# ScalarE scales the conditional sections of MLA, and TensorE sums the second section of the first norm

### What is the reference?

```python
mod = jax.nn.silu(c) @ w_ada[l] + b_ada[l]          # 1024 x 6144 weights, six sections of 1024 columns
shift1, scale1, gate1, shift2, scale2, gate2 = jnp.split(mod, 6, axis=-1)
h = rms_norm(x, norm1_g[l]) * (1.0 + scale1[:, None, :]) + shift1[:, None, :]
z = h @ w_in[l]
c_q, c_kv, k_pe, dq, dk, dv = jnp.split(z, offsets, axis=-1)
...
mla_out = mla_attention(q_nope, q_pe, k_nope, k_pe, v_mla)   # 4 heads, 8 query blocks of 128 each
d_out = diff_attention(dq[..., 0, :], dq[..., 1, :], dk[..., 0, :], dk[..., 1, :], dv, lam)
...
x = x + gate1[:, None, :] * mix
h2 = rms_norm(x, norm2_g[l]) * (1.0 + scale2[:, None, :]) + shift2[:, None, :]
```

### Which lines change?

In MLA, GpSimd handles four sections in place of three, and ScalarE does the scaling of each piece at the end of each of the 32 steps; GpSimd keeps the additions, the bias row, and the transfers. The differential attention's GpSimd part has no section left. In the first stage, the second section goes to TensorE: each of its eight pieces is multiplied, as stationary tile, by a column of the condition, in eight one-column matmuls, and VectorE adds the eight results per column. The loads begin with two tiles of x, the lambda rows move to SP's queue, the latent weights are loaded in eight transfers, and ScalarE touches the square-root function once ahead of the first tile.

```diff
@@ diff_attention, GpSimd: the loop over narrow_rows, in quarters of one section, is removed
-                for t in range(pieces):
...
-                    elif k < KD:
-                        pool.tensor_scalar(row, row, cond[:, k:k + 1], None, ALU.mult).then_inc(part_scaled, 1)
-                        pool.wait_ge(part_scaled, (KD - 1) * u + k)
-                        pool.tensor_tensor(narrow[:], narrow[:], row, ALU.add).then_inc(step, 1)
...
@@ diff_attention, SyncE
+                for n in range(2):
+                    sp.dma_start(x_rows[:, n, :], x_v[n]).then_inc(x_in[n], 16)
                 sp.dma_start(g.ident[:], a["const_ident"]).then_inc(ident_in, 16)
...
-                for n in range(NT):
+                for n in range(2, NT):
                     sp.dma_start(x_rows[:, n, :], x_v[n]).then_inc(x_in[n], 16)
...
-                sp.dma_start(lat_raw_w[:], win[:, :, 0:4 * P]).then_inc(lat_w_in, 16)
+                for k in range(KD):
+                    sp.dma_start(lat_raw_w[:, k, :], win[:, k, 0:4 * P]).then_inc(x_in[k], 16)
@@ diff_attention, TensorE
-                def section(i):
-                    pe.wait_ge(part, KD * (i + 1))
-                    sum_columns(pe, pcol[:, i * KD:(i + 1) * KD], acc[:, i, :], g.ones).then_inc(pcol_done, 1)
+                def section_piece(t):
+                    pe.wait_ge(sec_in[t], 32)
+                    for j in range(KD):
+                        o = pe.matmul(pcols[:, t * KD + j:t * KD + j + 1], sec[:, t, j * P:(j + 1) * P], g.cond[:, 0, t:t + 1], start=True, stop=True)
+                    o.then_inc(pcol_done, 1)
...
-                section(0)
-                section(1)
+                pe.wait_ge(part, KD)
+                sum_columns(pe, pcol, acc, g.ones).then_inc(pcol_done, 1)
+                pe.wait_ge(c_ready, 1)
+                for t in range(KD):
+                    section_piece(t)
                 latents()
@@ diff_attention, ScalarE
                 act.wait_ge(rows_clear, 2)
+                act.activation(little[:, 4, 5:6], g.eps[:], ACT.Sqrt)
                 square(0)
@@ diff_attention, VectorE
-                for t in range(KD, 2 * KD):
-                    add_section(t)
-                dve.wait_ge(pcol_done, 2)
+                dve.wait_ge(pcol_done, 1)
                 dve.wait_ge(vec_ready, 1)
-                dve.tensor_tensor(g.mod[:, 0, :], pcol, g.col["first_b"], ALU.add).then_inc(mod_ready, 1)
+                dve.tensor_tensor(g.mod[:, 0, 0:KD], pcol, g.col["first_b"][:, 0:KD], ALU.add).then_inc(mod_part, 1)
+                dve.wait_ge(pcol_done, KD + 1)
+                dve.tensor_reduce(g.mod[:, 0, KD:], pcols.rearrange("p (t j) -> p j t", j=KD), AX_X, ALU.add).then_inc(mod_part, 1)
+                dve.wait_ge(mod_part, 2)
+                dve.tensor_tensor(g.mod[:, 0, KD:], g.mod[:, 0, KD:], g.col["first_b"][:, KD:], ALU.add).then_inc(mod_ready, 1)
@@ mla_attention, GpSimd
-                    if k == 0:
-                        if i:
-                            pool.wait_ge(acc_out, 16 * i)
-                        pool.tensor_scalar(acc[:], row, cond[:, 0:1], None, ALU.mult).then_inc(step, 1)
-                    elif k < KD:
-                        pool.tensor_scalar(row, row, cond[:, k:k + 1], None, ALU.mult).then_inc(part_scaled, 1)
-                        pool.wait_ge(part_scaled, (KD - 1) * i + k)
-                        pool.tensor_tensor(acc[:], acc[:], row, ALU.add).then_inc(step, 1)
+                    if k < KD:
+                        pool.wait_ge(part_scaled, KD * i + k + 1)
                     else:
-                        pool.tensor_tensor(acc[0:1, :], acc[0:1, :], row[0:1, :], ALU.add).then_inc(step, 1)
-                    pool.wait_ge(step, t + 1)
+                        pool.wait_ge(part_in[t % 2], 16 * (t // 2 + 1))
+                    if k:
+                        pool.wait_ge(step, KD * i + k - 1)
+                        some = slice(0, P if k < KD else 1)
+                        pool.tensor_tensor(acc[some, :], acc[some, :], row[some, :], ALU.add).then_inc(step, 1)
+                        pool.wait_ge(step, KD * i + k)
@@ mla_attention, ScalarE
+                def scale_row(u):
+                    i, k = u // KD, u % KD
+                    t = PIECE * i + k
+                    act.wait_ge(part_in[t % 2], 16 * (t // 2 + 1))
+                    if k == 0 and i:
+                        act.wait_ge(acc_out, 16 * i)
+                    act.activation(rows[t % 2] if k else acc[:], rows[t % 2], ACT.Copy, scale=jobs[i][2][:, k:k + 1]).then_inc(part_scaled, 1)
...
                     if s < STEPS:
                         exponent(s)
+                    if s < KD * len(jobs):
+                        scale_row(s)
@@ build
-                diff_attention(nc, g, a, h_t, h_at, first_sections[3:])
+                diff_attention(nc, g, a, h_t, h_at)
...
-            mla_attention(nc, g, a, finished, first_sections[0:3])
+            mla_attention(nc, g, a, finished, first_sections)
```

More of the change, by code:

```diff
@@ L97 @@
 PIECE = KD + 1
-QUARTER = D // 4
 def swap_halves(sp, to, src, rows, done):
@@ L126, in rope_rotate, with diff_attention @@
     return dve.tensor_tensor(out, tmp[0:rows, 0, :], tmp[0:rows, 1, :], ALU.add)
-def diff_attention(nc, g, a, h_t, h_at, jobs):
+def diff_attention(nc, g, a, h_t, h_at):
     scale = float(DQK) ** -0.5
@@ L143, in diff_attention @@
                  "maxed nmax expd summed weighted combined probs turned pt_high pt_low vturned v_high v_low pv taken o_out "
-                 "lproj kproj lat_raw squared ssq rooted recip normed lat_high lat_low lat_out kpe_angle kpe_sum kpe_high kpe_low "
-                 "part_in0 part_in1 part_scaled step acc_out")
+                 "lproj kproj lat_raw squared ssq rooted recip normed lat_high lat_low lat_out kpe_angle kpe_sum kpe_high kpe_low")
         (w_in0, w_in1, w_high, w_low, w_used, proj, pj_out, swapped, cos_done, sin_done, roped, qk_high, qk_ready, scored0, scored1,
@@ L148, in diff_attention @@
          o_out, lproj, kproj, lat_raw, squared, ssq, rooted, recip, normed, lat_high, lat_low, lat_out, kpe_angle, kpe_sum, kpe_high,
-         kpe_low, part_in0, part_in1, part_scaled, step, acc_out) = sems(nc, g, " ".join("ad_" + s for s in names.split()))
-        w_in, part_in = (w_in0, w_in1), (part_in0, part_in1)
-        names = ("ident_in c_in lam_in rows_in rows_clear cs_in lat_w_in x_in0 x_in1 x_in2 x_in3 x_in4 x_in5 x_in6 x_in7 "
+         kpe_low) = sems(nc, g, " ".join("ad_" + s for s in names.split()))
+        w_in = (w_in0, w_in1)
+        names = ("ident_in c_in lam_in rows_in rows_clear cs_in x_in0 x_in1 x_in2 x_in3 x_in4 x_in5 x_in6 x_in7 "
                  "sec_in0 sec_in1 sec_in2 sec_in3 sec_in4 sec_in5 sec_in6 sec_in7 c_ready sq rt inv unit_done x_turned x_copied rows_turned vec_ready "
-                 "part pcol_done mod_ready affine h_high h_low lw_high lw_low lam_prod lam_sum lam_exp lam_ready")
-        (ident_in, c_in, lam_in, rows_in, rows_clear, cs_in, lat_w_in, x_in0, x_in1, x_in2, x_in3, x_in4, x_in5, x_in6, x_in7,
+                 "part pcol_done mod_part mod_ready affine h_high h_low lw_high lw_low lam_prod lam_sum lam_exp lam_ready")
+        (ident_in, c_in, lam_in, rows_in, rows_clear, cs_in, x_in0, x_in1, x_in2, x_in3, x_in4, x_in5, x_in6, x_in7,
          sec_in0, sec_in1, sec_in2, sec_in3, sec_in4, sec_in5, sec_in6, sec_in7, c_ready, sq, rt, inv, unit_done, x_turned, x_copied, rows_turned,
-         vec_ready, part, pcol_done, mod_ready, affine, h_high, h_low, lw_high, lw_low, lam_prod, lam_sum, lam_exp,
+         vec_ready, part, pcol_done, mod_part, mod_ready, affine, h_high, h_low, lw_high, lw_low, lam_prod, lam_sum, lam_exp,
          lam_ready) = sems(nc, g, " ".join("m_" + s for s in names.split()))
@@ L187, in diff_attention @@
         r2 = sb("r2", [P, 2])
-        narrow_rows = sb("narrow_rows", [P, 2, QUARTER])
-        narrow = sb("narrow", [P, QUARTER])
-        pieces = PIECE * len(jobs) * (D // QUARTER)
         ps = ctx.enter_context(nc.psum_tensor("ad_ps", [P, 2, T], F32))
@@ L203, in diff_attention @@
         sec = nc.alloc_sbuf_tensor_at("m_sec", [P, KD, D], F32, offset=h_at[0])
-        acc = nc.alloc_sbuf_tensor_at("m_acc", [P, 2, D], F32, offset=e0_at)
+        acc = nc.alloc_sbuf_tensor_at("m_acc", [P, D], F32, offset=e0_at)
         lat_raw_w = nc.alloc_sbuf_tensor_at("m_lat_raw_w", [P, KD, 4 * P], F32, offset=odd_at)
@@ L214, in diff_attention @@
         rows_t = ptr[:, 0:2, :]
-        pcol = po[:, 0:2 * KD]
+        pcol, pcols = po[:, 0:KD], pj[:, 0:KD * KD]
         col_rows = [[("norm1_g", a["norm1_g"], 8), ("norm2_g", a["norm2_g"], 8), ("q_g", a["q_a_norm_g"], 2),
@@ L254, in _ @@
             def _(pool):
[L255 to L271, removed]
-                for t in range(pieces):
[L273 to L277, removed]
-                    if k == 0:
-                        if u:
-                            pool.wait_ge(acc_out, 16 * u)
```

(46 more changed lines are left out.)

### What does the profiler show before the change?

The page is one execution under the profiler, slowest core; times in us unless marked ns, Lnnn a source line. Parts: engine busy times, 40 slices in busy tenths (PEclk is TensorE's granted clock), DMA queues, the critical chain, the costliest instruction groups (busy, mean ns, idle before and its releaser), DMA issues. The chain is left out here.

```text
span 2592.8 us, 31607 instructions
## 1 busy us (share of the span) xinstructions
PE 2377.0 (92%) x10766; PEld 1908.7 (74%) x10766; DVE 1729.1 (67%) x1998; ACT 1228.0 (47%) x1643; POOL 491.1 (19%) x474
## 2 busy tenths in 40 slices
PE   5979987898897699999999679999999999999998
PEld 4767765677676588777877558887878888888886
DVE  6378886566585799999999666445357666653344
ACT  5237665556522477767676461111653333332322
POOL 0760000777000010000000200000013332311100
PEclk8989997899897799999999879999999999999999
DMA  6241121339364899999999844433323222244453
GB/s 247 73 142 43 47 68 37 106 91 350 108 200 164 295 398 399 398 399 398 399 398 399 324 168 138 118 118 125 103 66 89 87 83 73 93 155 153 150 174 111
DMA packets 266601, 485.31 MB, mean 187 GB/s; under 512 B 20161, under 2 KB 126094, under 8 KB 265998
## 3 DMA queue, kind: packets, MB, share of 16 engines
q1 hardware_dynamic: 232734, 364.37, 40.4%
q0 software_dynamic: 27440, 98.62, 11.3%
q10 hardware_dynamic: 6336, 21.11, 2.0%
HBM read 402.25 MB, written 76.55 MB: 185 GB/s over the span
## 5 line engine op out<-in xcount | busy, mean ns | idle before, releaser
L2195 DVE TENSOR_TENSOR e_w<-e_raw,e_w 128x1024 fp32r<-128x1024 f32 x384 | 442.3, 1219 | 45.1 <-ACT e_w L2259 44.7
L2259 ACT ACTIVATE e_w<-e_raw 128x1024 fp32r<-128x1024 f32 x384 | 376.5, 1050 | 174.7 <-PE e_pgu L112 143.6
L112 PE MATMUL e_pgu<-e_w,e_xt 128*128 128x512 f32 x1536 | 369.1, 397 | 10.6 <-DVE e_w L2195 5.3
L112 PEld LDWEIGHTS e_pgu<-e_w,e_xt 128*128 128x128 f32 x1536 | 286.1, 189 | 85.2 <-DVE e_w L2195 17.8
L112 PE MATMUL s_ps<-h,s_w 128*128 128x512 f32 x1152 | 268.3, 394 | 2.1 <-DVE h L2623 2.1
L112 PEld LDWEIGHTS s_ps<-h,s_w 128*128 128x128 f32 x1152 | 218.0, 190 | 48.5 <-DVE h L2623 2.3
L112 PE MATMUL w_ps<-w_out,w_ring 128*128 128x512 f32 x1056 | 245.5, 392 | 1.9 <-DVE w_ring L3275 1.9
L112 PE MATMUL w_ps<-y 128*128 128x512 f32 x1056 | 240.2, 389 | 1.4 <-DVE w_o_full L3440 1.0
L112 PEld LDWEIGHTS w_ps<-w_out,w_ring 128*128 128x128 f32 x1056 | 199.3, 189 | 45.0 <-DVE w_out L3282 2.3
L112 PEld LDWEIGHTS w_ps<-y 128*128 128x128 f32 x1056 | 198.0, 188 | 43.4 <-issue 1.4
L112 PE MATMUL w_ps<-y,w_ring 128*128 128x512 f32 x816 | 195.8, 398 | 3.3 <-ACT w_h L3071 3.0
(11 more groups left out here) (437 smaller groups left out, 3967.6 us busy)
## 6 DMA issues: line engine op xcount, KB each, us to landing
e_raw<-in_w_expert_gate_dram SPq DMA_DIRECT2D x128, 512.0 KB, 11.4
e_raw<-in_w_expert_up_dram SPq DMA_DIRECT2D x128, 512.0 KB, 10.5
e_raw<-in_w_expert_down_dram SPq DMA_DIRECT2D x128, 512.0 KB, 10.9
w_raw<-in_ffn_w_gate_up_dram SPq DMA_DIRECT2D x48, 512.0 KB, 6.2
w_o_full<-in_ffn_w_down_dram SPq DMA_DIRECT2D x44, 512.0 KB, 4.0
y_rows<-am_zrow SPq DMA_DIRECT2D x4, 4352.0 KB, 34.3
y_rows<-e_yo ACTq DMA_DIRECT2D x32, 512.0 KB, 6.3
section_rows<-in_ada_w_dram POOLq DMA_DIRECT2D x32, 512.0 KB, 3.9
```

The costliest lines, as they stand in the source:

```text
L112: o = pe.matmul(out, stat[i], mov[j], start=start and n == 0, stop=stop and n == 2)
L2195: dve.tensor_tensor(w[1][:, slot % CUT], raw[:, slot], w[0][:, slot % CUT].bitcast(F32), ALU.subtract).then_inc(low, 1)
L2259: act.activation(w[0][:, slot % CUT], raw[:, slot], ACT.Copy).then_inc(high, 1)
```

### What were the times without the change?

| | |
|---|---|
| profiled execution | 2594.44 us |
| its span | 2592.8 us |
| PE busy | 2377.0 us (92%) |
| DVE busy | 1729.1 us (67%) |
| ACT busy | 1228.0 us (47%) |
| POOL busy | 491.1 us (19%) |
| first stage up to the first latent matmul | 0 to 52.47 us |
| MLA | about 456 to 670 us of the span |

### What was expected?

The prediction took ScalarE's order, not busy time, to bound MLA's steps. Passes +20, borders +12, contention -3 and first stage +3 gave +32 us, trimmed to +28: 2623 us, range 2597 to 2650.

### Faster or slower?

Run time went up by 2.4%.

The changed kernel takes 2657.93 us (2654.88 to 2659.82 in 4 runs) against 2595.09 us: 62.8 us more, ratio 1.0239 (95% interval 1.0223 to 1.0256). The forecast was 2623 us, range 2597 to 2650: the direction held, the size did not. The profiled execution took 2654.88 us, its span is 2653.0 us.

What follows compares the result with a forecast made beforehand.

Steps and rivals of the forecast that it cites:

- the stalls at the borders between sections: MLA, three section borders: ScalarE waits for GpSimd's additions and the store, some 5 us each, 4 counted: +12 us.
- the clock and the start of TensorE's sum in the first stage: First stage: column sums 15.6 us fast, 28.6 slow; start about 2.5 us earlier; even if fast, 14 lost if slow: +3 us.
- the trimming: Whole kernel: the summed loss of +32 us cut to +28 us for slack that could not be seen.
- the passes behind the exponents: MLA: an added ScalarE pass of about 1.1 us lengthens the loop in full in about 18 of 32 steps: +20 us.
- What came back: Differential attention: less contention of GpSimd with VectorE may return 3 us.

### Why was the prediction right in direction and wrong in size?

**Main cause.** The kernel became 62.8 us slower (2657.93 against 2595.09 us) because ScalarE's in-order work sets MLA's pace, and the change put a pass into that order at the end of every step and a wait for a store at the start of three sections. MLA, first to last exponent, grew from 199.8 to 250.6 us, some 30 us of it at the waits and some 21 by the passes; with ScalarE's part left out and the four sections still loaded, added and stored there, it took 199.5 us, and the kernel 2606.7 us, 51.2 less. The remaining loss is the second section of the first norm on TensorE: with it back on VectorE alone, the kernel took 2640.26 us, 17.7 less than the changed kernel. Some 6 us of this loss came back ahead of MLA.

**Which steps failed.** The forecast was 28 us of loss, 34.8 us too little. Some 18 us of that are the stalls at the borders between sections, 12 the clock and the start of TensorE's sum in the first stage, 4 the trimming; the passes behind the exponents were priced well, and 3 us more came back than forecast.

**The passes: right mechanism, right size.** The prediction held that a pass behind the exponent lengthens the loop of exponent, copy, weighing, eviction and projection in about 18 of 32 steps, for 20 us. The loop step shown lengthened from 6.62 to 7.66 us. The 25 steps that are neither at a border nor right behind one grew by 17.5 us, 17 of them by 0.74 us or more; with about 1 us for the pass in each of the three border steps that makes some 21 us (an estimate). Moving the pass alone to a point where ScalarE waits for TensorE anyway brought the kernel to 2632.16 us and made MLA 22.2 us shorter, and what was left of its growth, 28.6 us, stood at the borders.

**The borders: right mechanism, the larger step that failed.** The prediction let 4 us of stall stand at each of three borders, 12 us: a chain of two GpSimd operations and a store, nearly 12 us, against a step of 6.6 us, which leaves some 5 us, of which one was dropped without a row for it. The waits were 6.94, 7.06 and 10.82 us, 24.8 together. The chain was right at the first two borders: at the first the last pass of the section ends at 527.77 us and the next may start at 539.43. What it was set against was too long: the next pass was due 4.7 us after the last one ended, because the first step of a head is short (5.77 us from exponent to exponent). And one store time was taken for all: the third store, issued at 669.06 us, was over only at 678.01, 8.9 us, against 5.1 at the first border. The buffer for the expert rows was being cleared then, with a DMA share of 1.05 from 667 to 684 us; that this was the reason no run shows. Finally, the prediction put at nothing what the wait does to TensorE, which idles 8 to 12 us in it and starts again at the lower clock: sixteen matmuls took 5.30 to 5.93 us, and 3.88 at the first border of the kernel that has the wait on GpSimd. The three steps with a wait and the three behind them grew by 33.3 us; less the passes, the borders cost about 30 us in place of 12 (an estimate). With the wait moved from ScalarE to GpSimd alone, the kernel took 2641.26 us, and MLA shrank by 19.4 us for 14.6 us of waiting removed.

**The first stage: the other step that failed.** The prediction priced eight groups of one-column matmuls at 15.6 us at the fast clock and 28.6 at the slow one, said that the fast clock and a start about 2.5 us earlier would make the stage even and the slow clock lose some 14 us, and then counted 3 us. It was the slow one: 27.45 us, the first latent matmul 15.3 us later. The clock is about 12 us of that, by the fast rate of the first group (an estimate); and the earlier start did not come, the reduction ahead of the sums starting at 34.42 us, before at 34.32. The reading "1.95 us, fast" came from one group that ran right behind transposes; it showed what one group costs while the clock is still up, not that such groups keep it up. From 36.2 us on, where they ran alone, the granted clock was 0.50 (1.2 GHz) and stayed there for 27 us of unbroken work. In the three other kernels with the same sums it was still 1.00 when they began and 0.50 from 39.5 us at the latest, and they took 25.31 to 26.67 us. The Trainium skill, page "TensorE: Matmul & The Clock Gate", section "Why this matters for your kernels", advises to keep TensorE busy without a break to get the full rate; this trace does not agree for one-column matmuls with a weight load each, which left no gap and stayed at half rate.

**What came back: about right for what it named.** The prediction gave 3 us for less contention of GpSimd with VectorE. The stretch of VectorE's work from the latents' remainders to the first maximum of the differential attention went from 40.0 to 37.5 us, as 128x1024 additions and products with two operands in SBUF took 1.25 to 1.75 us each before and 1.22 after. The longest one of that stretch before, and the same operation after:

```profile
140.29 1.75 DVE L803 TENSOR_TENSOR ad_spare<-ad_spare,cos_sin 128x1024 f32<-128x1024 f32 x1
...
154.57 1.22 DVE L768 TENSOR_TENSOR ad_spare<-ad_spare,cos_sin 128x1024 f32<-128x1024 f32 x1
```

In all five kernels without GpSimd's section there, the time from the first latent matmul to the first exponent of the differential attention was 2.3 to 3.5 us shorter than before. The Trainium skill, page "SBUF — State Buffer", section "Who interferes with whom", says that such VectorE instructions contend with GpSimd instructions that read SBUF; this trace agrees (1.75 us with GpSimd at work, 1.22 without). In all, 6.1 us came back between the first latent matmul and MLA. The rest is not settled: the differential attention's stretch from first to last exponent, the same code in all kernels with the change, varied from 263.5 to 267.0 us in five profiled executions, against 267.6 before. No kernel left out GpSimd's section there alone.

**The trimming.** 4 us were taken off the sum for slack that could not be seen. There was none: with ScalarE's part left out MLA was 51.1 us shorter and the kernel 51.2 us faster, and with the section back on VectorE the 16.7 us won at the first latent matmul were still 17.5 us at MLA's start.

By stages: 15.3 - 6.1 + 50.8 + 0.2 = 60.2 us, the difference of the two spans.

### What carries over to other kernels?

An engine that is 61% busy can still set the pace: before giving it more work, follow one step's order on it, and put the work where it waits for somebody else; a 1.15 us pass lengthened the loop step shown by 1.04 us behind the exponent, and by nothing ahead of an eviction that waited for TensorE. (ScalarE was busy for 122 of 200 us of MLA before, and for 154 of 251 us after.) A wait for a store belongs on an engine that is off the path, never in the order of one that others wait for. A row that shows a short burst at the fast clock does not price a long run of the same instruction: sixteen records took 1.95 us, and 128 took 27.45.

### What did the runs show of the hardware that was not expected?

One-column f32 matmuls with a 128x128 weight load each ran at 0.214 us a record (27.45 us for 128) with TensorE busy throughout and its clock granted at half; the first group of the same form, behind transposes, ran at 0.122 us (1.95 for 16). The clock fell while TensorE worked: in the kernel without ScalarE's scaling it was 1.00 for the first 1.3 us of these sums and 0.50 from 39.5 us on, with PE and its weight loads busy throughout. What it would take to hold the clock in such a sum was not tried.
